# First weight split on another engine, and modulation columns by transposes and a sum

## The edit

The first weight block is split on GpSimd, after the power that gives the root of the first tiles, and no longer on VectorE. The selecting matrix `pick` and its making go; `turn_mods` transposes each 128x128 block of partial sums instead, and `make_cols` first adds the four quads of a block on VectorE. The factor 0.5 moves into ScalarE's copy.

```diff
@@ -149,7 +149,7 @@
     scale1 = sb("scale1", [P, KT])
-    cond_tanh, pick = sb("cond_tanh", [P, 2 * KT]), sb("pick", [P, 2])
+    cond_tanh, mod_sum = sb("cond_tanh", [P, 2 * KT]), sb("mod_sum", [P, 2, 2, 2])
     gq = sb("gq_scaled", [P, 1])
@@ -222,8 +222,8 @@
     ident_cleared, ident_ready, half_ready = sem("ident_cleared"), sem("ident_ready"), sem("half_ready")
-    consts_ready, cond_tanhed, cond_cleared, cond_made, picked, pick_made = (
-        sem(n) for n in ("consts_ready", "cond_tanhed", "cond_cleared", "cond_made", "picked", "pick_made"))
+    consts_ready, cond_tanhed, cond_cleared, cond_made, mods_folded = (
+        sem(n) for n in ("consts_ready", "cond_tanhed", "cond_cleared", "cond_made", "mods_folded"))
     mods_summed, mods_taken, mods_turned, cols_made = (
@@ -234,6 +234,7 @@
     first_spread, first_taken, x_scaled = sem("first_spread"), sem("first_taken"), sem("x_scaled")
+    first_w_split = sem("first_w_split")
     h_made, h_rounded, h_split = sem("h_made"), sem("h_rounded"), sem("h_split")
@@ -278,17 +279,20 @@
 
+        if n == 0:
+            return first_w_split, 1
         if n in POOL_SPLITS:
             return w_split_pool, POOL_SPLITS.index(n) + 1
-        return w_split, n + 1 - sum(other < n for other in POOL_SPLITS)
+        return w_split, n - sum(other < n for other in POOL_SPLITS)
 
...
 
-        at = 4 * GROUPED[group_of(j)].index(j)
-        return banks[:, B_MOD, at:at + 2], banks[:, B_MOD, at + 2:at + 4]
+        places = sorted(other % 3 for other in GROUPED[group_of(j)])
+        at = 2 * places.index(j % 3) * P
+        return banks[:, B_MOD, at:at + 2 * P].rearrange("p (s q c) -> p s c q", s=2, q=QUADS)[:, :, 0:2, :]
 
@@ -518,6 +522,9 @@
                                     ).then_inc(first_rooted, 1)
+            pool.wait_ge(w_hi, 1)
+            nc.gpsimd.tensor_tensor(w_a[:, 0, 1, :], raw[0][:], w_a[:, 0, 0, :].bitcast(F32), ALU.subtract
+                                    ).then_inc(first_w_split, 1)
             for t in range(FIRST, FIRST + 2):
@@ -653,15 +660,12 @@
 
-                if i == 0:
-                    pe.wait_ge(pick_made, 1)
                 pe.wait_ge(mods_taken, i + 1)
...
                         at = (2 * places.index(j % 3) + s) * P
-                        last = nc.tensor.matmul(mod_places(j)[s], mod_part[i % 2][:, at:at + P], pick[:],
-                                                start=True, stop=True)
+                        last = nc.tensor.transpose(banks[:, B_MOD, at:at + P], mod_part[i % 2][:, at:at + P], ident[:])
                 last.then_inc(mods_turned, 1)
@@ -675,7 +679,7 @@
                 for weights, first_banks, done in ((w_a, FIRST_K, k_done), (w_b, FIRST_V, v_done)):
-                    pe.wait_ge(w_split, 2 * j + 1 + int(weights is w_b))
+                    pe.wait_ge(*split_count(2 * j + int(weights is w_b)))
                     for t, bank in enumerate(first_banks):
@@ -934,7 +938,8 @@
                 part = slice(0, 2 * P * len(GROUPED[j]))
-                nc.scalar.activation(mod_part[j % 2][:, part], banks[:, B_MOD, part], ACT.Copy).then_inc(mods_taken, 1)
+                nc.scalar.activation(mod_part[j % 2][:, part], banks[:, B_MOD, part], ACT.Copy, scale=0.5
+                                     ).then_inc(mods_taken, 1)
 
@@ -1254,7 +1259,9 @@
                 dve.wait_ge(mods_turned, group_of(j) + 1)
-                shift, scale = mod_places(j)
+                nc.vector.tensor_reduce(mod_sum[:, j % 2], mod_places(j), AX.X, ALU.add).then_inc(mods_folded, 1)
+                dve.wait_ge(mods_folded, j + 1)
+                shift, scale = (mod_sum[:, j % 2, s] for s in range(2))
                 nc.vector.tensor_scalar(b_col[:, :, j], shift, cols[:, C_SHIFT + j:C_SHIFT + j + 1], None, ALU.add)
@@ -1294,11 +1301,6 @@
                                            op1=ALU.mult).then_inc(cond_made, 1)
-            dve.wait_ge(ident_ready, 1)
-            nc.vector.tensor_reduce(pick[:], ident[:].rearrange("p (q c) -> p c q", q=QUADS)[:, 0:2, :], AX.X, ALU.add
-                                    ).then_inc(picked, 1)
-            dve.wait_ge(picked, 1)
-            nc.vector.tensor_scalar(pick[:], pick[:], 0.5, None, ALU.mult).then_inc(pick_made, 1)
             dve.wait_ge(cols_in, 16)
@@ -1309,7 +1311,6 @@
                                     ).then_inc(first_meaned, 1)
-            split_w(0)
             dve.wait_ge(consts_ready, 1)
```

## What the kernel has to compute

```python
mod = jax.nn.silu(cond) @ w_ada + b_ada
shift, scale, gate = jnp.split(mod, 3, axis=-1)
...
h = rms_norm(x, norm_g[layer]) * (1.0 + scale) + shift
hc = rms_norm(ctx, norm_g[layer]) * (1.0 + cscale) + cshift
z = h @ w_in[layer]
```

## Baseline

| what | value |
|---|---|
| median of 3 runs (lowest 384.37, highest 437.71) | 385.79 us |
| the profiled execution's own time | 386.75 us |
| its span, slowest core (5); all cores | 384.9 us; 380.3 to 384.9 us |
| TensorE busy, VectorE busy, GpSimd busy | 97%, 52%, 26% |
| GpSimd split of a weight block (L533), mean | 1309 ns |
| selecting products of a two-block group (L663 x8), from 47.24 us | 0.95 us |
| the power of the first tiles on GpSimd (L519), from 17.60 us | 1.01 us |
| ScalarE's rounding of the first weight block, from 19.52 us | 0.62 us |

### Profiler output for the unedited kernel

One profiled execution on the slowest core, in us unless ns is written; L12 is line 12 of the kernel. 1 busy time (PEld: TensorE's weight loads), 2 busy tenths in 40 slices (PEclk: granted clock), 3 DMA queues, 4 the chain that ended last, 5 costly groups with the idle time before them and its releaser, 6 DMA issues.

```text
span 384.9 us, 6072 instructions; the slowest of 8 cores (380.3 to 384.9 us)
## 1 busy us (share of the span) xinstructions
PE 372.6 (97%) x2242; PEld 305.6 (79%) x2242; DVE 201.6 (52%) x454; ACT 171.4 (45%) x357; POOL 98.9 (26%) x93
## 2 busy tenths in 40 slices
PE   8699999999999999999999999999999899999996
PEld 8486677888888888888888888878787788788885
DVE  1355566685666604679314784543566566313322
ACT  3234236662545413625434912454697677602200
POOL 2100000432222001052550530007369856100000
PEclk9769999999999999999999999999999999999999
DMA  7998764349777443873729337314466673603022
GB/s 196 308 320 262 242 213 157 98 149 212 175 150 170 102 143 80 302 220 73 250 71 285 118 111 203 110 49 126 148 182 196 188 219 106 217 5 110 27 92 100
DMA packets 40642, 62.41 MB, mean 162 GB/s; under 512 B 17604, under 2 KB 22212, under 8 KB 39588
## 3 DMA queue, kind: packets, MB, share of 16 engines
q1 hardware_dynamic: 40612, 62.02, 54.3%
HBM read 57.29 MB, written 7.01 MB: 167 GB/s over the span
## 4 chain that ended last, share of the span: by engine, by line
PE 80%; issue 9%; POOL 6%; DMA 3%; DVE 1%; ACT 0%; SPq 0%; POOLq 0%; DVEq 0%
PE banks L305 21%; PE banks L306 21%; PE banks L307 21%; POOL bias L550 4%; PE banks L834 3%; PE banks L812 3%; DMA x_T<-x_first 3%; PE banks L650 2%; PE banks L799 2%; PE banks L610 2%; POOL act_lo L569 1%; PE banks L628 1%; PE banks L776 1%; PE banks L663 1%; DVE squares_T L1266 1%
## 5 line engine op out<-in xcount | busy, mean ns | idle before, releaser
L305 PE MATMUL banks<-act_hi,w_a 128*128 128x512 f32 x160 | 63.4, 396 | 0.0
L307 PE MATMUL banks<-act_hi,w_a 128*128 128x512 f32 x160 | 62.4, 390 | 0.0
L306 PE MATMUL banks<-act_lo,w_a 128*128 128x512 f32 x160 | 62.3, 390 | 0.0
L923 ACT ACTIVATE w_a<-w_raw 128x512 fp32r<-128x512 f32 x64 | 38.2, 628 | 38.3 <-DMA w_raw<-weights 24.6
L1182 DVE TENSOR_TENSOR w_a<-w_raw,w_a 128x512 fp32r<-128x512 f32 x52 | 34.2, 687 | 38.7 <-ACT w_a L923 38.7
L550 POOL TENSOR_TENSOR bias<-mask,bias 128x440 f32<-128x440 f32 x32 | 36.2, 1146 | 15.1 <-DMA bias<-bias_tables 15.1
L305 PE MATMUL banks<-w_a,act_hi 128*128 128x512 f32 x96 | 38.7, 403 | 0.0
L516 POOL TENSOR_TENSOR h_rstd<-h_meansq,minus_half 128x8 f32<-128x8 f32 x14 | 23.9, 1710 | 54.1 <-DVE h_meansq L1224 54.1
L306 PE MATMUL banks<-w_a,act_hi 128*128 128x512 f32 x96 | 37.6, 392 | 0.0
L307 PE MATMUL banks<-w_a,act_lo 128*128 128x512 f32 x96 | 37.5, 391 | 0.0
L1465 DVE CUSTOM_DVE_ANT_0 scores<-banks,bias 128x696 f32<-128x696 f32 x32 | 28.0, 879 | 18.1 <-PE banks L799 13.0
(11 more groups left out here) (126 smaller groups left out, 684.6 us busy)
## 6 DMA issues: line engine op xcount, KB each, us to landing
w_raw<-weights SPq DMA_DIRECT2D x72, 256.0 KB, 4.2
mod_blocks<-w_mod SPq DMA_DIRECT2D x8, 1024.0 KB, 9.0
bias<-bias_tables SPq DMA_DIRECT2D x32, 220.0 KB, 3.6
w_gate<-w_gate SPq DMA_DIRECT2D x8, 512.0 KB, 6.3
x_t<-x_rows SPq DMA_DIRECT2D x6, 512.0 KB, 5.7
x_cols<-x_columns SPq DMA_DIRECT2D x6, 512.0 KB, 8.6
v_win<-v_rows SPq DMA_DIRECT2D x12, 240.0 KB, 4.8
v_rows<-v_sb SPq DMA_DIRECT2D x32, 80.0 KB
```

Of the source, the lines that this page charges most:

```text
L305: nc.tensor.matmul(bank, left[0], right[0], start=first, stop=False)
L306: nc.tensor.matmul(bank, left[0], right[1], start=False, stop=False)
L307: return nc.tensor.matmul(bank, left[1], right[0], start=False, stop=last)
L923: nc.scalar.activation(w_slot(n)[:, 0, :], raw[n % RAW][:], ACT.Copy).then_inc(w_hi, 1)
```

## Measured

Change in run time: -0.57%.

| | before | after |
|---|---|---|
| median | 385.79 us (384.37 to 437.71) | 382.69 us (382.33 to 383.39, 5 runs) |
| ratio after/before, 95% interval | | 0.9943 [0.992, 0.9966] |
| span of the profiled execution, slowest core | 384.9 us | 380.5 us |
| TensorE matmul busy | 372.6 us (x2242) | 368.2 us (x2226) |

The kernel is about 0.6% faster. The medians differ by 3.1 us; the ratio stands for 2.2 us (0.0057 of 385.8), and its interval reaches from 1.3 to 3.1 us. The high values among the runs (437.71 us) belong to executions in which the cores of a die run at a lower clock; the ratios leave them out.

The account below looks back on a forecast made before the run. TensorE, busy 97% of the span, was taken as the bound. A turn saving of 0.8 us less some 0.2 us lost gave 0.6 us off 385.8, so 385.2 us, range 383.6 to 386.9 us.

Parts of the forecast that it names:

- TensorE bounds the stage: Whole stage: TensorE, busy 97% of the span, was taken to set its time.
- The saving of the turn, "0.8 us at most": TensorE's five turns of modulation sums: transposes replacing selecting matmuls were to save 0.8 us at most in all.
- my own figures, 0.95 and 0.58 us: Turn of a two-block group: eight matmuls put at 0.95 us, the four transposes replacing them at 0.58 us.
- about 0.2: Saving in us entered in the sum for each of the three two-block turns.
- The sum of quads on VectorE costs little, as block 1 has 0.3 us of room: VectorE before each block's columns: reduce about 0.2 us with wait; block 1's split ended 30.71 us, TensorE came 31.00.
- The fear of 2.4 us from eight reduces: Strongest way to a slower kernel: eight reduces of 0.3 us each push splits behind TensorE's arrival, giving 388.2 us.
- The first split off VectorE brings at most 0.3 us: Before the first product: moving the 0.69 us weight split brings activations perhaps 0.3 us forward, into a wait that isn't binding.
- the dummy products hold the first product: At the first product, about 24.1 us: TensorE's dummy products, from 20.73 us for 3.76 us, were the binding wait.
- The start value: Whole kernel: 385.2 us forecast, from 385.8 us before the change.

## Looking back

### Why the prediction was wrong

**The cause of the outcome.** The kernel became faster because TensorE, which is busy 97% of the span and hardly waits in the stretches between the later groups, spends less time in the turns of the modulation sums. A group of two blocks took 0.81 us from the turn's start to the next product with eight passes of selecting products and takes 0.35 us with four transposes. Three such turns give 1.4 us; the turn of the single block 1 gives 0.23 us (0.36 to 0.13). That is 1.6 us, beside a measured gain of 1.5 us. With the turn alone changed the kernel took 383.66 us, beside 385.08 before and 383.45 for the whole change. With the whole change and eight dummy products of TensorE, which brought the two-block turns back to 0.81 us and that of block 1 to 0.36 us, it took 384.63 us: that is within the measurement of the kernel before (ratio 0.9992 [0.9978, 1.0006]).

**TensorE bounds the stage.** Right for the later groups. The saving in each turn is found nearly whole in the distance between the groups: 11.87 us before, 11.43 after.

**The saving of the turn, "0.8 us at most".** This is the step that failed. Each two-block turn was put at about 0.2 us and measured 0.46, block 1 at under 0.1 and measured 0.23, the first turn at 0.1 and measured 0.29 in the profiled core (0.71 to 0.42, at the low clock): 1.9 us where I had 0.8. The first turn's part need not reach the end: in a core at the full clock it was 0.09 us (0.37 to 0.28), and in seven of the eight cores of the profiled execution after, the first product then waited for activations, for 0.42 to 1.57 us. Several things were mixed. The spacing of a transpose was taken as a group's busy time over its count, 27.7 us over 192; this includes what surrounds the transposes there, and the row is unchanged after. From two to four transposes the recorded group grows from 0.38 to 0.60 us, 0.11 us for each, where a selecting product, recorded as two passes, costs 0.225 us ((0.81 - 0.36) / 2: the old turns of eight and of four passes are four and two products). And even my own figures, 0.95 and 0.58 us, gave 0.37 and not the "about 0.2" that went into the sum. One read of the next product's start behind the selecting products (0.81 us) would have shown how much there was to lose.

The Trainium skill, "TensorE: Matmul & The Clock Gate", section Terms, calls the transpose mode of trn2 "4× faster for FP32". The trace agrees in direction, with 0.11 us for a transpose against 0.23 us for an FP32 product, a factor of two; but the product here has only 2 columns against the transpose's 128, so that it isn't a test of the figure.

**The sum of quads on VectorE costs little, as block 1 has 0.3 us of room.** Right for block 1 and the later ones. The reduce took 0.17 us, and block 1 was split at 27.44 us where TensorE loaded for it at 27.49 us, 0.25 us behind the load before instead of 0.23. The room was used up, with nothing lost to speak of. The fear of 2.4 us from eight reduces didn't come true. The first block is another matter: in a core at the full clock TensorE waits for its activations anyway, and there the sum lies in the way. With the turn alone changed, the first product came 4.09 us behind the turn in one such core, where it came 3.72 us behind it before; of that the sum and its wait, 0.21 us (18.64 to 18.85), are a part. Timeline of after, core 5, VectorE's split of block 1 and TensorE's weight loads around it:

```profile
26.75 0.69 DVE L1292 TENSOR_TENSOR act_lo<-hf,act_hi 128x512 fp32r<-128x512 f32 x1 [0.36 <-ACT act_hi L960]
...
27.24 0.19 PEld L311 LDWEIGHTS banks<-w_b,act_lo 128*128 128x128 f32 x1
...
27.49 0.19 PEld L309 LDWEIGHTS banks<-w_a,act_hi 128*128 128x128 f32 x1
```

**The first split off VectorE brings at most 0.3 us.** Right in size, as far as the measurement goes: with the split alone moved the kernel took 384.78 us, beside 385.08, a ratio of 0.9989 [0.9974, 1.0005]. The reason was only half right. I had the dummy products hold the first product, which is so where the clock is at 1.2 GHz (3.76 us for them); where it is at 2.4 GHz they take some 2 us and the activations are waited for. There the move did bring the first product forward. In three of the five such cores TensorE then waited 0.59 to 1.54 us for the modulation weights of a later group, where the lead was lost or cut; in the other two it didn't wait.

**The start value.** Predicted were 385.2 us from 385.8, measured 382.69. The medians of the first measurement differ by 3.1 us, and its ratio, 0.9943 [0.992, 0.9966], stands for 2.2 us; the second one gives 1.5 us with many more runs (0.996 [0.9947, 0.9974]), and the two intervals overlap. So the second size is the better known. The mean start of TensorE's first sums, those of the squares of the tokens, was 14.30 us in the profiled execution before and 13.74 after, which no part of the change touches, and the mean clock of its cores was 0.992 against 0.997. Of the 2.5 us between 385.2 and 382.69, about 1 us is the turn (1.5 us gained in the larger measurement, 0.6 predicted); the other 1.5 us is what the medians of the same pair of kernels differ by between the two measurements. What made that part, loads landing earlier or the clock, was not tested.

### What to carry to other kernels

On the engine that bounds the stage, size a small operation by the distance from its start to the start of the next one in the same place; neither the row's duration nor busy time over count is that distance. Moving a few columns to partitions with FP32 products of 2 columns is dear: the profile records each as two passes with a weight load of 128 columns apiece, 0.225 us together. A transpose took half of that on TensorE, 0.11 us, and the short sum of 0.17 us went to an engine with room. And when an early start is bought, look for the next load further down that may be waited for anyway.

### What the runs showed of the hardware

While GpSimd splits a block of 128x512, some of VectorE's operations are held up and others are not. Timeline of the whole change, repeated, core 0 (start, duration, engine, line):

```profile
17.44 1.27 POOL L526 TENSOR_TENSOR w_a<-w_raw,w_a 128x512 fp32r<-128x512 f32 x1 [0.90 <-ACT w_a L927]
17.95 0.17 DVE L1262 TENSOR_REDUCE mod_sum<-banks 128x4 f32<-128x16 f32 x1
18.16 0.57 DVE L1265 TENSOR_SCALAR b_col<-mod_sum,cols_sb 128x2 f32<-128x2 f32 x1
...
24.71 0.23 DVE L1265 TENSOR_SCALAR b_col<-mod_sum,cols_sb 128x2 f32<-128x2 f32 x1
```

The same operation takes 0.23 us at 24.71 and 0.57 us at 18.16, where it ends at 18.73, as GpSimd ends at 18.71. In all 8 cores of that execution it ends 0.02 to 0.03 us behind GpSimd's row. The reduce, which reads PSUM (`banks`, where TensorE writes its results), keeps its 0.17 us. With the selecting products the same column came straight from PSUM and took 0.22 us inside GpSimd's 1.27, while the modulation of `x_T`, which reads the tile and its columns from SBUF (the memory of the other tiles), grew from 0.55 to 0.79 us (kernel with the split alone moved, core 2). Take the operation's usual time off its end, and both were let go a little ahead of the end of GpSimd's row, by an estimate 0.21 us (18.71 - (18.73 - 0.23)) and 0.26 us (18.51 - (18.80 - 0.55)). In core 7 of that second kernel, where the modulation started 0.27 us ahead of that end, it took 0.55 us.

The Trainium skill, "SBUF — State Buffer", section Who interferes with whom, says that a VectorE operation in a 2-port performance mode, which `tensor_scalar` can enter, contends with GpSimd for a shared port pair and that the one issued second blocks fully, and that `tensor_reduce` never contends. The trace agrees, with 0.34 us for one `tensor_scalar` of two columns and none for the reduce; in which mode an operation ran, no run here shows.

So moving the first split to GpSimd puts its own end into VectorE's path to the first block. Where the dummy products ran at the full clock, the first product came 3.61 to 3.79 us behind the first turn in the four such cores of the whole change, repeated, and 2.87 to 3.09 us in the five such cores with the split alone moved. The sum of quads and its wait have a share in that difference, 0.21 us (17.95 to 18.16).
